# Gate slabs in two PSUM banks, GpSimd's low parts behind VectorE's remainders, branch slabs ahead of the last values

## The chip, the cores and the metric

The kernel runs on one core of a Trainium2 chip. The metric is the device time of one execution in microseconds (us). Three runs of the kernel before took 690.73, 691.91 and 694.3 us; their median is 691.91 us. All durations below come from one profiled execution of 691.4 us.

## The reference, cut to what matters

One decoder layer for 512 tokens and a model width of 1024, in float32:

```python
h = rms_norm(x, g_mix)
qa, ka, va, qb, kb, vb, ga, gb = split(h @ w_in)      # ga, gb: 1024 columns each
ya = moba_attention(qa, ka, va)                       # 8 heads, causal over 512 tokens
yb = swa_attention(qb, kb, vb, sinks)                 # 8 heads, window 128
merged = sigmoid(ga + b_a) * (ya @ w_branch_a) + sigmoid(gb + b_b) * (yb @ w_branch_b)
x = x + merged @ w_out
x = x + square(relu(rms_norm(x, g_ffn) @ w_ff1)) @ w_ff2
```

Every float32 operand of a matrix product is split into a high part and a low remainder, and each product is three matmuls (high by high, high by low, low by high).

## The kernel before, in words

**Slabs.** The weights are cut into slabs of 128 x 1024 values, numbered through the whole kernel: 18 for q, k and v, 16 for the gates (`G_GATE` = 18), 8 for the branches (`G_BRANCH` = 34), then the output projection and the FFN. SyncE's queue loads slab g into one of four raw buffers, once the low part of slab g - 4 is made (line 474). ScalarE makes the high part (`split_hi`, line 722) into one of two buffers, once TensorE has finished slab g - 2. GpSimd makes the low part (`split_lo`, lines 604 to 608, counter `w_lo_ready`). A gate slab or branch slab is 24 matmuls of 512 columns (8 contraction tiles by three products).

**The attention stage** goes in 32 steps. A step is one pair of heads and one tile of 128 queries; four steps are one pair of heads, from the longest row of keys to the shortest. Steps 0 to 15 are the window heads (at most 256 keys), steps 16 to 31 the causal heads (up to 512 keys). Each engine runs its own loop over the steps, with semaphores between them; the order within each loop is written out by hand.

- TensorE, step s (lines 1759 to 1776): the scores of a group of steps where one begins (they wait for the maxima of all steps before, `max_ready`), one half of gate slab s // 2 (`gate_part`; the first half in even steps, the second in odd ones), and in even steps the values of steps s - 4 and s - 3 (`values(s - 3)`), which wait for the turned probabilities of these two steps from ScalarE, VectorE and GpSimd.
- VectorE, step s (lines 1304 to 1323): in even steps `gate_scale((s - 2) // 2)` (line 1284), which reads the finished gate slab from its PSUM bank and counts `acc_read`; `reciprocals(s - 1)` (lines 1251 and 1254: a reciprocal and a scaling, both of 2 columns, after ScalarE's exponentials); `turned_lo(s - 3)` (line 1273, which waits for the values before and for the transposes); the maxima of step s (line 1243, after the scores); `parts_2(s - 1)` (line 1261: the two remainders of step s - 1, after GpSimd's `normalise`; counter `part_2_ready`); in steps 7, 11, 15 and so on `y_sums` (line 1294).
- GpSimd, step s (lines 658 to 671): `normalise(s - 1)` (line 629, after VectorE's scaling), `turned_lo(s - 3)` (line 640), in odd steps the low part of one gate or branch slab, in steps 9, 13, 17 and so on `y_lo` (line 646). In step 11 the low part comes first in the step instead.
- ScalarE, step s (lines 881 to 900): `turned_hi(s - 3)` (line 857), in even steps the high part of a slab (line 722), in steps 8, 12 and so on `y_hi` (line 878), then the exponentials of step s (line 838).
- SyncE's queue: two transposes per step (`turn`, line 520), issued as soon as a remainder is made, and between them the slab loads (line 475) and, in every second pair of steps, two loads of bias rows (line 486).

Gate slab 0 goes to bank 6 and every later one to bank 0 (`gate_bank`, line 411), so gate slab j waits until VectorE has read slab j - 1 (line 1749).

**The end of the stage** (lines 1798 to 1816). After step 31 TensorE runs the values of steps 28 and 29, then works on the last two steps, whose probabilities are turned by TensorE (`probs_transpose`) into banks 5 and 6 and copied out by ScalarE (line 847, which waits for the values before, since it writes over what they read) and VectorE (line 1279). The branch slabs lie between: slab n is a product of four tiles of the window heads (`branch_b`) and one of four tiles of the causal heads (`branch_a`), in two banks. ScalarE's loop makes, in step 32, first the copy of step 30 (line 847), then the high part of slab 35 (branch slab 1), then `y_hi(6)`; after its loop GpSimd makes `y_lo(6)` and then the low part of slab 35 (lines 672 and 673). The low part of slab 36 (branch slab 2) is VectorE's (line 1341), after the two products that read branch slab 0.

Of the kernel before, what the change touches and what calls it, by code (L numbers as in the profile page):

```python
# [42 lines left out]
G_GATE = N_QKV  # L43
G_BRANCH = G_GATE + N_GATE
# [39 lines left out]
STEPS = 4 * NH // 2  # L84
TURNED = STEPS - 2
# [9 lines left out]
def build(nc, x_t, slabs, params, table, onehot, tab_dram, out):  # L95
# [3 lines left out]
    with ctx:  # L99
# [9 lines left out]
        def sem(name):  # L109
            return ctx.enter_context(nc.semaphore(name))  # L110
# [37 lines left out]
        bank = [ctx.enter_context(nc.psum_tensor(f"bank{i}", [P, 512], F32)) for i in range(8)]  # L148
# [77 lines left out]
        acc_read = sem("acc_read")  # L226
# [25 lines left out]
        part_2_ready, pool_lo_ready = sem("part_2_ready"), sem("pool_lo_ready")  # L252
# [21 lines left out]
        def v_count(slab):  # L274
            return sum(kind == "v" for kind in QKV_KIND[:slab])

        def read(g):

            return g - N_QKV + 1
# [5 lines left out]
        def is_v(g):  # L285
            return QKV_KIND[g] == "v"
# [12 lines left out]
        def key_tiles(i, qt):  # L299

            nk = min(2, qt + 1) if i < 8 else qt + 1
            return qt + 1 - nk, nk
# [105 lines left out]

        def gate_bank(j):

            return bank[0] if j else bank[6]

        def branch_banks(n):

# [175 lines left out]
        def _(pool):  # L590
# [13 lines left out]
            def split_lo(g, count):  # L604

                pool.wait_ge(w_hi_ready, count)
                pool.tensor_tensor(w_lo[:, g % WS, :], w_raw[:, g % RAW, :],  # L607
                                   w_hi[:, g % WS, :].bitcast(F32), ALU.subtract).then_inc(w_lo_ready, 1)


            def qk_split_lo(g):

                t, n = QKV_TILE[g], qk_count(g)
                pool.wait_ge(qk_hi_ready, n + 1)
                pool.tensor_tensor(qk_lo[:, t, :], pre[n % 2], qk_hi[:, t, :].bitcast(F32),
                                   ALU.subtract).then_inc(qk_lo_ready, 1)

            def normalise(step):

                for u, i, e, qt in units(step):  # L620
                    n = P * key_tiles(i, qt)[1]
                    pool.wait_ge(rec_ready, rec_count(step))
                    to = probs[:, u % 4, 0:n]
                    if step < TURNED:
                        to = plane(parts_home(u), 0, n)
                        if step >= 2:

                            pool.wait_ge(turned[step % 2], turned_count(step - 2))
                    pool.tensor_scalar(to, probs[:, u % 4, 0:n], rec[:, u % 8:u % 8 + 1], 1.0,
                                       ALU.mult, ALU.mult).then_inc(probs_ready, 1)  # L630
# [25 lines left out]
                if s - 4 >= N_VA:  # L656
                    qk_split_lo(s - 4)
            for step in range(STEPS + 1):
                weights = G_GATE + 2 + (step - 3) // 2 if step >= 3 and step % 2 else None
                if step == STEPS // 2 - 5:  # L660
                    split_lo(weights, weights + 3)
                if step >= 1:
                    normalise(step - 1)
                if 0 <= step - 3 < TURNED:
                    turned_lo(step - 3)
                if step == 4:
                    qk_split_lo(LAST_Q)
                if weights and step != STEPS // 2 - 5:
                    split_lo(weights, weights + 3)
                if step >= 9 and step % 4 == 1:  # L670
                    y_lo(step // 4 - 2)
# [869 lines left out]
        def _(pe):  # L1541
# [50 lines left out]
            def qkv_read(g):  # L1592

                if g < N_VA:
                    pe.wait_ge(va_lo_ready, g + 1)
                elif is_v(g):
                    pe.wait_ge(pre_v_ready, v_count(g) + 1)
                else:
                    pe.wait_ge(pre_ready, qk_count(g) + 1)
# [102 lines left out]
            def lo_count(u):  # L1702

                return u // 2 + 1 if u < 2 * TURNED else u - TURNED + 1

            def probs_transpose(step):
                for u, i, e, qt in units(step):
                    pe.wait_ge(probs_ready, u + 1)
                    if step > TURNED:

                        pe.wait_ge(pt_lo_ready, lo_count(u - 2))
                    k0, nk = key_tiles(i, qt)
                    for j in range(nk):
                        r = P * (k0 + j)
                        last = pe.transpose(bank[5 + e][:, r:r + P], probs[:, u % 4, P * j:P * j + P], ident[:, :])
                    last.then_inc(pt_done, 1)

            def values(step):

                for (u, i, e, high), (_, _, _, low) in zip(units(step - 1), units(step)):  # L1720
                    pe.wait_ge(pt_hi_ready, 2 * step + 2)
                    pe.wait_ge(pt_lo_ready, lo_count(2 * step + 1))
                    pe.wait_ge(pool_lo_ready, min(step + 1, TURNED))
                    if high == QT - 1 and i >= 2:

                        pe.wait_ge(y_sum_ready, i - 1)
                    v = 0 if i < 8 else 1 + i // 2 - 4
                    of = {qt: set(range(key_tiles(i, qt)[0], sum(key_tiles(i, qt)))) for qt in (low, high)}
                    shared = sorted(of[low] & of[high])
                    work = [(r, low, 2) for r in shared] + [(r, qt, 1) for qt in (low, high)  # L1730
                                                            for r in sorted(of[qt] - set(shared))]
                    for r, qt, count in work:
                        at = e if count == 2 or qt == high else e + 2
                        slots, qs = slice(at, at + 2 * count - 1, 2), query_columns(qt, count)
                        keys = slice(P * r, P * r + P)
                        parts = (va_parts[:, r, v - 1, :, :] if v else vb_parts[:, r, :, :])[:, 2 * e:2 * e + 2, :]
                        both = parts.rearrange("p a d -> p (a d)")
                        pe.matmul(y_bank(e)[:, qs], both, pt_hi[:, slots, keys],  # L1738
                                  start=(count == 2 and r == shared[0]), stop=False, skip_group_check=True)
                        last = pe.matmul(y_bank(e)[0:HD, qs], parts[:, 0, :], pt_lo[:, slots, keys],  # L1740
                                         start=False, stop=((r, qt, count) == work[-1]), skip_group_check=True)
                    last.then_inc(values_done, 1)

            def gate_part(j, kts, stop):
                g = G_GATE + j
                if kts[0] == 0:
                    pe.wait_ge(w_lo_ready, g)
                    if j:
                        pe.wait_ge(acc_read, read(g - 1))
                    else:  # L1750
                        qkv_read(g - 5)
                last = slab_part(g, gate_bank(j), from_x, kts, kts[0] == 0, stop)
                if stop:
                    last.then_inc(slab_done, 1)
# [23 lines left out]
            def branch_b(n, kts=(0, 1, 2, 3)):  # L1778

                g = G_BRANCH + n  # L1780
                if kts[0] == 0:
                    pe.wait_ge(w_lo_ready, g)
                    if n == 0:
                        pe.wait_ge(acc_read, read(g - 1))
                    elif n == 1:
                        pe.wait_ge(max_ready, 2 * STEPS)
                    else:
                        pe.wait_ge(acc_read, read(g - 2))
                slab_part(g, branch_banks(n)[0], lambda kt: from_qk(Y_B + kt), kts, kts[0] == 0, kts[-1] == 3)

            def branch_a(n, kts):
                last = slab_part(G_BRANCH + n, branch_banks(n)[1], lambda kt: from_qk(Y_A + kt - 4), kts,
                                 kts[0] == 4, kts[-1] == 7)
                if kts[-1] == 7:
                    last.then_inc(slab_done, 1)


            values(STEPS - 3)
            probs_transpose(STEPS - 2)
            branch_b(0, (0, 1))  # L1800
            probs_transpose(STEPS - 1)
            branch_b(0, (2, 3))
            values(STEPS - 1)

            pe.wait_ge(max_ready, 2 * STEPS)
            pe.wait_ge(y_lo_ready, NH // 2 - 1)
            branch_a(0, [4, 5, 6])
            branch_b(1)
            pe.wait_ge(y_lo_ready, NH // 2)
            branch_a(0, [7])  # L1810

            pe.wait_ge(acc_read, read(G_BRANCH - 1))
            branch_a(1, [4, 5, 6, 7])
            for n in range(2, N_BRANCH):
                branch_b(n)
                branch_a(n, [4, 5, 6, 7])
# [163 lines left out]
```

## Time and profile before

| | |
|---|---|
| median of three runs | 691.91 us |
| the profiled execution | 691.4 us, of which the span on the core is 689.5 us |
| TensorE busy in the span | 655.0 us (95%) |
| VectorE, ScalarE, GpSimd busy | 545.6 (79%), 386.5 (56%), 345.2 (50%) us |
| mean granted TensorE clock | 0.995 of full speed |

The profile's page gives the busy share of each engine over the whole span; what a stage costs is read from views of a stretch: the sums of waits (who waited for whom), the timeline (start, duration, engine, line, operation, output <- input, and in brackets the idle time before it and what ended it), and busy time by stretch. The attention stage with the gate slabs lies between about 111 and 266 us; the branch slabs' first part follows until 283 us.

### The profile page before, as it was taken

Reading aid. Unit: us, or ns where it says so; the run is one execution under the profiler, and the core shown is the slowest. Engines: PE = TensorE matmul, PEld = TensorE weight load, DVE = VectorE, ACT = ScalarE, POOL = GpSimd, SP = SyncE. Lnnn points to the kernel's source line nnn. Section 1 sums busy time; section 2 is a strip of 40 time slices with the busy share of each in tenths; the row PEclk is TensorE's granted clock in tenths of the full one; section 3 lists DMA queues with packets and bytes.
Section 4 is the critical chain, followed back from the end, with each engine's and each line's share of the span. In section 5 each row is a group of like instructions: output and inputs, shape, how many; then the busy total and the mean of one; then the engine's idle time right before and its main releaser. Section 6 shows DMA issues by size and latency. Waiting matters only on the chain.

```text
span 689.5 us, 9557 instructions
## 1 busy us (share of the span) xinstructions
PE 655.0 (95%) x3076; PEld 538.7 (78%) x3076; DVE 545.6 (79%) x761; ACT 386.5 (56%) x686; POOL 345.2 (50%) x227
## 2 busy tenths in 40 slices
PE   9999999888788787999999999999999999999998
PEld 7888887666567566888887888888888888888886
DVE  6667998978777874787558978789787887978898
ACT  7568776665545555554778725355462544536360
POOL 1257666665466565344447624544353464535532
PEclk9999999999899999999999999999999999999999
DMA  8332323356655554445853141512224241321303
GB/s 314 98 116 82 105 93 100 86 123 130 140 129 131 121 135 111 135 146 185 235 138 107 61 154 61 183 61 91 96 82 156 61 156 60 117 94 31 122 1 122
DMA packets 66558, 80.48 MB, mean 117 GB/s; under 512 B 46379, under 2 KB 47659, under 8 KB 66524
## 3 DMA queue, kind: packets, MB, share of 16 engines
q1 hardware_dynamic: 57788, 77.44, 37.2%
q10 hardware_dynamic: 8736, 2.62, 2.0%
q8 instruction: 17, 0.28, 0.2%
q14 instruction: 17, 0.14, 0.1%
HBM read 67.27 MB, written 2.16 MB: 101 GB/s over the span
## 4 chain that ended last, share of the span: by engine, by line
PE 78%; DVE 8%; ACT 4%; issue 4%; POOL 2%; ACTq 1%; DMA 1%; SPq 0%; DVEq 0%; POOLq 0%
PE bank L1547 16%; PE bank L1549 16%; PE bank L1548 16%; PE bank L1857 7%; PE bank L1858 7%; PE bank L1855 7%; PE bank L1648 3%; DVE planes L1261 2%; POOL w_lo L607 2%; PE bank L1698 1%; PE bank L1738 1%; ACTq L928 1%; DVE store L1284 1%; DVE qk_lo_again L1261 1%; ACT store L937 1%
## 5 line engine op out<-in xcount | busy, mean ns | idle before, releaser
L607 POOL TENSOR_TENSOR w_lo<-w_raw,w_hi 128x1024 fp32r<-128x1024 f32 x77 | 192.7, 2507 | 223.0 <-ACT w_hi L722 200.9
L1547 PE MATMUL bank<-x_hi,w_hi 128*128 128x512 f32 x304 | 122.4, 403 | 26.9 <-DVE store L1284 25.4
L1547 PE MATMUL bank<-qk_hi,w_hi 128*128 128x512 f32 x320 | 125.0, 391 | 0.5 <-POOL w_lo L607 0.5
L1549 PE MATMUL bank<-qk_hi,w_lo 128*128 128x512 f32 x320 | 124.5, 389 | 0.0
L1548 PE MATMUL bank<-qk_lo,w_hi 128*128 128x512 f32 x320 | 124.5, 389 | 0.0
L1549 PE MATMUL bank<-x_hi,w_lo 128*128 128x512 f32 x304 | 119.7, 394 | 0.0
L1548 PE MATMUL bank<-x_lo,w_hi 128*128 128x512 f32 x304 | 119.4, 393 | 0.0
L722 ACT ACTIVATE w_hi<-w_raw 128x1024 fp32r<-128x1024 f32 x80 | 83.7, 1054 | 36.2 <-PE bank L1549 32.8
L1547 PEld LDWEIGHTS bank<-x_hi,w_hi 128*128 128x128 f32 x304 | 57.8, 190 | 44.3 <-issue 30.5
L1430 DVE SCALAR_TENSOR_TENSOR store<-bank,softmax,store 128x512 f32<-128x512 f32 x101 | 72.0, 742 | 23.7 <-PE bank L1858 23.7
L1858 PE MATMUL bank<-v_parts,x_lo 128*128 128x512 f32 (+1 forms) x218 | 84.4, 387 | 0.0
L1855 PE MATMUL bank<-v_parts,x_hi 128*128 128x512 f32 (+1 forms) x218 | 84.4, 387 | 0.0
L1547 PEld LDWEIGHTS bank<-qk_hi,w_hi 128*128 128x128 f32 x320 | 60.1, 188 | 13.7 <-issue 0.9
L1549 PEld LDWEIGHTS bank<-qk_hi,w_lo 128*128 128x128 f32 x320 | 60.1, 188 | 12.5
L1548 PEld LDWEIGHTS bank<-qk_lo,w_hi 128*128 128x128 f32 x320 | 60.1, 188 | 12.4
L1549 PEld LDWEIGHTS bank<-x_hi,w_lo 128*128 128x128 f32 x304 | 57.7, 190 | 12.6
L1548 PEld LDWEIGHTS bank<-x_lo,w_hi 128*128 128x128 f32 x304 | 58.0, 191 | 11.3
L973 ACT ACTIVATE v_parts<-qk_lo_again 128x1024 fp32r<-128x1024 f32 x21 | 21.5, 1055 | 57.3 <-DVE qk_lo_again L1373 45.9
L1855 PEld LDWEIGHTS bank<-v_parts,x_hi 128*128 128x128 f32 x218 | 40.9, 188 | 8.4
L1858 PEld LDWEIGHTS bank<-v_parts,x_lo 128*128 128x128 f32 x218 | 40.9, 188 | 8.3
L1857 PE MATMUL bank<-pt_hi,x_hi 128*128 128x512 f32 x120 | 46.7, 389 | 0.0
L838 ACT ACTIVATE probs<-probs,softmax 128x257 f32<-128x257 f32 (+5 forms) x64 | 33.2, 520 | 20.0 <-DVE softmax L1243 19.2
(182 smaller groups left out, 1227.6 us busy)
## 6 DMA issues: line engine op xcount, KB each, us to landing
w_raw<-slabs SPq DMA_DIRECT2D x80, 512.0 KB, 3.4
bias_m<-slabs SPq DMA_DIRECT2D x16, 512.0 KB, 3.5
qk_hi_again<-slabs SPq DMA_DIRECT2D x16, 512.0 KB, 5.0
store<-x_t SPq DMA_DIRECT2D x16, 256.0 KB, 4.1
bias_m<-tab_dram SPq DMA_DIRECT2D x8, 256.0 KB, 4.6
out<-store SPq DMA_DIRECT2D x7, 256.0 KB, 2.1
bias_m<-tab_dram SPq DMA_DIRECT2D x8, 128.0 KB, 4.3
plane_rows<-planes SPq DMA_TRANSPOSE x46, 2.6
```

The source lines that it names most:

```text
L607: pool.tensor_tensor(w_lo[:, g % WS, :], w_raw[:, g % RAW, :], w_hi[:, g % WS, :].bitcast(F32), ALU.subtract).then_inc(w_lo_ready, 1)
L722: act.activation(w_hi[:, g % WS, :], w_raw[:, g % RAW, :], ACT.Copy).then_inc(w_hi_ready, 1)
L838: act.activation(probs[:, u % 4, 0:n], probs[:, u % 4, 0:n], ACT.Exp, scale=-1.0, bias=neg[:, u % 8:u % 8 + 1], accum_out=den[:, u % 8:u % ...
L973: act.activation(high, from_, ACT.Copy).then_inc(unit_hi_ready, 1)
L1261: dve.scalar_tensor_tensor(out=plane(parts_home(u), 1, n), in0=probs[:, u % 4, 0:n], scalar=rec[:, u % 8:u % 8 + 1], in1=plane(parts_home( ...
L1430: dve.scalar_tensor_tensor(out=to, in0=product, scalar=factor(j, m), in1=to, op0=ALU.mult, op1=ALU.add).then_inc(ready, 1)
L1547: pe.matmul(out_, wh, xh, start=first, stop=False)
L1548: pe.matmul(out_, wh, xl, start=False, stop=False)
L1549: last = pe.matmul(out_, wl, xh, start=False, stop=end)
L1855: pe.matmul(to, u_high, high[:, p, cols], start=(opens and p == 0), stop=False, skip_group_check=True)
L1857: pe.matmul(to, u_high, low[:, p, cols], start=False, stop=False, skip_group_check=True)
L1858: last = pe.matmul(to, u_low, high[:, p, cols], start=False, stop=(p == 1), skip_group_check=True)
```

## The change

Gate slabs alternate between bank 6 (even) and bank 0 (odd), and slab j waits for the read of slab j - 2; the first two wait for the q, k and v slabs that held these banks. The first transposes into bank 6 at the end wait for the read of gate slab 14, the last one there. GpSimd makes the low part of a slab in every even step from 2 to 30 (before: in every odd step from 3 to 31), after `normalise` and `turned_lo`, and after a new wait for VectorE's remainders of the step before. At the end of the stage the order on TensorE changes.

```diff
         def gate_bank(j):
-            return bank[0] if j else bank[6]
+            return bank[0] if j % 2 else bank[6]
...
             for step in range(STEPS + 1):
-                weights = G_GATE + 2 + (step - 3) // 2 if step >= 3 and step % 2 else None
-                if step == STEPS // 2 - 5:
-                    split_lo(weights, weights + 3)
                 if step >= 1:
                     normalise(step - 1)
                 if 0 <= step - 3 < TURNED:
                     turned_lo(step - 3)
                 if step == 4:
                     qk_split_lo(LAST_Q)
-                if weights and step != STEPS // 2 - 5:
+                if step >= 2 and step % 2 == 0 and step < STEPS:
+                    weights = G_GATE + 2 + (step - 2) // 2
+                    pool.wait_ge(part_2_ready, 2 * min(step, TURNED))
                     split_lo(weights, weights + 3)
                 if step >= 9 and step % 4 == 1:
                     y_lo(step // 4 - 2)
...
                     if step > TURNED:
                         pe.wait_ge(pt_lo_ready, lo_count(u - 2))
+                    else:
+                        pe.wait_ge(acc_read, read(G_GATE + 14))
...
                 if kts[0] == 0:
                     pe.wait_ge(w_lo_ready, g)
-                    if j:
-                        pe.wait_ge(acc_read, read(g - 1))
+                    if j >= 2:
+                        pe.wait_ge(acc_read, read(g - 2))
                     else:
-                        qkv_read(g - 5)
+                        qkv_read((G_GATE - 5, G_GATE - 3)[j])
...
+            branch_b(0, (0, 1))
+            probs_transpose(STEPS - 2)
+            branch_b(0, (2, 3))
             values(STEPS - 3)
-            probs_transpose(STEPS - 2)
-            branch_b(0, (0, 1))
             probs_transpose(STEPS - 1)
-            branch_b(0, (2, 3))
+            branch_b(1)
             values(STEPS - 1)
 
             pe.wait_ge(max_ready, 2 * STEPS)
             pe.wait_ge(y_lo_ready, NH // 2 - 1)
             branch_a(0, [4, 5, 6])
-            branch_b(1)
+            pe.wait_ge(acc_read, read(G_BRANCH - 1))
+            branch_a(1, [4, 5, 6])
             pe.wait_ge(y_lo_ready, NH // 2)
             branch_a(0, [7])
-
-            pe.wait_ge(acc_read, read(G_BRANCH - 1))
-            branch_a(1, [4, 5, 6, 7])
+            branch_a(1, [7])
```

## Rows read from the trace of the kernel before

**Rows 1.** The page: the span of the profiled execution.

```profile
span 689.5 us, 9557 instructions
```

**Rows 2.** Sums of waits, 118.6 to 266.4 us: total us, times, longest us.

```profile
PE bank L1547 <- DVE store L1284: 25.4, 13, 2.5
...
DVE pt_lo L1273 <- PE bank L1740: 18.5, 12, 2.9
```

**Rows 3.** Busy time by stretch, cut where VectorE reads a gate slab; then clock, DMA.

```profile
118.70:135.71 17.01, 14.65 (x90) 11.76 (x90) 15.41 (x41) 12.41 (x39) 11.11 (x14) 1.00 0.40 87
135.71:145.31 9.60, 7.94 (x50) 6.43 (x50) 6.99 (x23) 4.68 (x17) 5.21 (x7) 1.00 0.69 147
145.31:155.25 9.94, 8.12 (x54) 6.69 (x54) 7.80 (x20) 7.25 (x22) 6.29 (x8) 1.00 0.33 87
155.25:163.44 8.19, 6.52 (x32) 5.23 (x32) 7.83 (x22) 4.17 (x15) 5.41 (x7) 1.00 0.73 165
163.44:174.19 10.75, 8.26 (x54) 6.76 (x54) 7.67 (x19) 7.24 (x22) 6.22 (x8) 1.00 0.49 83
174.19:185.38 11.19, 9.02 (x38) 6.85 (x38) 7.91 (x22) 5.16 (x18) 5.21 (x7) 0.85 0.81 150
185.38:196.90 11.52, 9.85 (x54) 8.00 (x54) 7.24 (x19) 5.89 (x15) 7.02 (x8) 0.85 0.30 77
196.90:206.71 9.81, 7.46 (x38) 5.72 (x38) 8.44 (x22) 4.53 (x14) 6.10 (x7) 1.00 0.94 207
206.71:217.42 10.71, 9.03 (x58) 7.53 (x58) 7.32 (x20) 6.78 (x17) 7.16 (x8) 1.00 0.34 82
...
258.57:266.35 7.78, 6.56 (x32) 5.24 (x32) 5.52 (x19) 4.31 (x13) 5.68 (x7) 1.00 0.78 176
266.35:283.08 16.73, 14.39 (x78) 11.99 (x79) 6.84 (x14) 9.91 (x17) 5.04 (x6) 1.00 0.23 65
```

**Rows 4.** Timeline of VectorE, steps 18 and 19.

```profile
196.90 0.68 DVE L1284 TENSOR_TENSOR store<-bank,r_all 128x512 f32<-128x512 f32 x1
...
198.60 1.46 DVE L1261 SCALAR_TENSOR_TENSOR planes<-probs,softmax,planes 128x384 f16<-128x384 f32 x2
...
201.59 0.43 DVE L1273 TENSOR_SCALAR pt_lo<-store 128x512 fp32r<-128x512 f16 x1 [1.24 <-PE bank L1740]
...
202.75 2.62 DVE L1261 SCALAR_TENSOR_TENSOR qk_lo_again<-probs,softmax,qk_lo_again 128x256 f16<-128x256 f32 x1
205.29 1.39 DVE L1294 TENSOR_TENSOR y_both<-bank,store 64x512 f32<-64x512 f32 x2
```

**Rows 5.** Timeline of GpSimd: the low parts of step 11 and of step 19.

```profile
157.68 2.55 POOL L607 TENSOR_TENSOR w_lo<-w_raw,w_hi 128x1024 fp32r<-128x1024 f32 x1
...
202.46 2.63 POOL L607 TENSOR_TENSOR w_lo<-w_raw,w_hi 128x1024 fp32r<-128x1024 f32 x1
```

**Rows 6.** Timeline of VectorE, step 11: the scaling.

```profile
158.41 1.85 DVE L1254 TENSOR_SCALAR softmax<-softmax 128x2 f32<-128x2 f32 x1
```

**Rows 7.** Timeline of ScalarE, step 20: the turned high parts of step 17.

```profile
206.50 0.94 ACT L857 ACTIVATE pt_hi<-plane_rows 128x384 fp32r<-128x384 f16 x2 [2.03 <-DMA plane_rows<-planes]
```

**Rows 8.** Timelines of the end of the stage: TensorE, ScalarE, GpSimd and VectorE.

```profile
268.69 0.36 PE L1738 MATMUL bank<-pt_hi,v_parts 128*128 128x256 f32 x1 [2.74 <-POOL pt_lo L640]
...
280.36 0.39 PE L1547 MATMUL bank<-qk_hi,w_hi 128*128 128x512 f32 x1
...
270.92 0.66 ACT L847 ACTIVATE pt_hi<-bank 128x256 fp32r<-128x256 f32 x2 [3.52 <-PE bank L1715]
...
273.13 1.29 POOL L646 TENSOR_TENSOR qk_lo<-y_both,qk_hi 128x512 fp32r<-128x512 f32 x1 [4.69 <-ACT qk_hi L878]
274.37 2.41 POOL L607 TENSOR_TENSOR w_lo<-w_raw,w_hi 128x1024 fp32r<-128x1024 f32 x1
...
281.77 1.22 DVE L1341 TENSOR_TENSOR w_lo<-w_raw,w_hi 128x1024 fp32r<-128x1024 f32 x1
```

**Rows 9.** Busy time by stretch where TensorE's clock fell (columns as in rows 3).

```profile
175.00:180.00 5.00, 4.99 (x18) 4.05 (x19) 2.26 (x10) 1.30 (x5) 2.35 (x5) 0.66 0.57 157
```

## The prediction

> **What bounds the kernel now.** The page gives the span, 689.5 us of an execution of 691.4 [rows 1]; the change touches only 118.7 to 283.1 us. Next, the sums of waits in the stage: TensorE waited 25.4 us, in 13 pieces, for VectorE to read a gate slab [rows 2]. That isn't yet a price: VectorE in turn waited 18.5 us for TensorE's values [rows 2]. So I cut the stage where VectorE begins to read a gate slab. Each stretch is a double step, and here TensorE is busy for only 6.5 to 9.9 us of 8.2 to 11.5 [rows 3]: neither engine bounds it, the loop through both does.
>
> The timeline of steps 18 and 19 shows the loop: read the slab, maxima and remainders until 200.06, scaling, a wait for the values, maxima, remainders, the sums of y, the next read at 206.71 [rows 4]. One duration stands out. The remainder of 256 columns at 202.75 took 2.62 us and ended with GpSimd's low part, which began at 202.46 and took 2.63 [rows 4, 5]; two of 384 columns took 1.46 together [rows 4]. VectorE held still for some 2 us while GpSimd subtracted. The same happened to a scaling of two columns (1.85 us, under the low part of step 11) [rows 5, 6].
>
> **Part 1: the low parts move.** Fifteen subtractions of about 2.5 us [rows 5] move from odd steps to even ones, behind the remainders. They remain; what changes is what stands under them. In the new place VectorE next waits for ScalarE's exponentials and then for the values (1.24 us idle in step 19 [rows 4]), so part of the lock falls into idle time. The scaling of the odd step will be held, and with it GpSimd's own `normalise`, which is queued behind the subtraction and feeds the next remainders. SyncE's slab loads wait for the low part four slabs back, done long before; the transposes keep their place behind the remainders.
>
> The trace has this arrangement once: in step 11 the low part already runs early, right after the even step's remainders. That double step (155.25 to 163.44) took 8.19 us, its neighbours 9.60 to 11.19 [rows 3].
>
> New lengths, along VectorE and GpSimd:
> - Double steps that end with the sums of y (6, 10, 14): about 2.7 until the remainders end (an estimate, under the 3.16 of the wider tiles below), 2.5 for the low part, 0.2 scaling, 1.8 for maxima and remainders, 1.4 for the sums: 8.6 from rows of like work [rows 4, 5]; the one measured took 8.19 [rows 3]. I take 8.5.
> - The others among the window heads (8, 12): no sums of y, but GpSimd's `y_lo` (1.3 us [rows 8]) competes with the second remainder: 7.6 if it wins, 8.8 if not. I take 8.2.
> - Causal heads, with sums (18, 22, 26): 3.16 until the remainders end (196.90 to 200.06 [rows 4]), then 2.5, 0.2, 1.7 and 1.4: 9.0.
> - Causal heads, without (16, 20, 24, 28): 8.65 (TensorE's second gate half then ends last) to 9.45 (the remainder behind `y_lo`). I take 9.1.
> - 118.70 to 135.71: no change. TensorE's one wait for a low part goes, but this low part now lies on VectorE's last q normalisation, and the maxima before the scores of step 4 come some 2 us later.
> - The last, 7.78 [rows 3]: 8.0, as GpSimd's low part now precedes a `normalise`.
>
> Sum: 17.0 + (3 x 8.5 + 2 x 8.2) + (4 x 9.1 + 3 x 9.0) + 8.0 = 130.3 us, against 147.65 (118.70 to 266.35 [rows 3]; the pair from 196.90 to 217.42 stands for three): **-17.3 us**. Bounds: -21 (every race with `y_lo` won), and about -8.5 if the lock costs the same in its new place and only the wait for the bank goes.
>
> **Part 2: two banks.** By themselves they free only the first half of a gate slab (12 matmuls, 2.7 us: 280.36 to 283.08 [rows 3, 8]) to run ahead; the values after it still wait for the turned parts of VectorE and GpSimd in that same step. In double steps with sums the held scaling ends last, so the banks give nothing; in the six others from step 8 on, the second gate half would end about 1.1 us later without them. So some 7 of the 17.3 need both edits together. The Trainium skill, page "TensorE: Matmul & The Clock Gate", section on how HAM oscillation bites, reports a matmul kernel to which PSUM double-buffering gave no further gain. By that the two banks would be worth nothing here; the rows do show a wait for the bank.
>
> **Part 3: the end of the stage.** Before, from the read of gate slab 15 (266.35) to branch slab 2 (283.08): 16.73 us [rows 3]. TensorE idled 2.74 us for GpSimd's turned part, then ran the values [rows 8]. After, counted from that read:
> - branch slab 0's first half waits for the read and ends at 2.2; the values' operands are ready at 2.3 (268.69 [rows 8]). Values and transposes took 2.2 (268.69 to 270.92 [rows 8]); they and the second half (1.4) end at 5.9. So the wait is filled, but the last values but one end 1.4 later.
> - ScalarE's copy of step 30 needs these values, and behind it on ScalarE stand the high part of slab 35 and `y_hi(6)`, behind that on GpSimd `y_lo(6)` and slab 35's low part: 270.92 to 276.78, 5.86 us [rows 8]. New end: 11.8. Before, TensorE had branch slab 0, the last values and nine matmuls of `branch_a` to run meanwhile. Now branch slab 1 is next in order, and needs just this low part: **TensorE idles nearly 6 us.**
> - Branch slab 1's half 2.7 (14.6), the last values about 0.8, an estimate as half of the others (15.4), 18 matmuls 4.1 (19.5), tile 7 of slab 0 0.7 (20.2).
> - Slab 36's low part ended 2.63 after tile 7 (280.36 to 282.99 [rows 8]); `branch_a(1)` used to cover that with 2.7 us, now with 0.7. Slab 2 begins at 22.9: **+6.2 us.**
> - TensorE's clock fell to the lower level (1.2 GHz; 0.66 granted on average from 175 to 180 us [rows 9]) after a gap of some 2.5 us, in one more place, and not after the other gaps of that length. At that level twelve matmuls lose up to 2.7 us; in a stretch like 175 to 180, 5 x 0.34 = 1.7. After a gap of 6 us I count 1.6; bounds 0 and 2.7.
>
> The Trainium skill, in the same section, holds that TensorE, left idle long enough, starts the next matmuls cold. By that rule the fall here is certain; by the two places among 13 gaps it would be worth 0.3.
>
> Part 3: **+7.8 us**, bounds +5 and +9. After slab 2 nothing changes but the start.
>
> **Sum.** 691.4 - 17.3 + 7.8 = 681.9; the execution lies 0.5 under the median, so 682.4 for the median.
>
> **Rivals.**
> 1. *The lock only moves.* The held scaling delays `normalise` and so the remainders by all that they gained: stage -8.5, end +7.8, 691.2. For it: the 1.85 us of the scaling [rows 6]. Against: 8.19 us in the very double step that has it [rows 3].
> 2. *TensorE becomes the bound.* If every race goes well, the double steps from 135.71 to 258.57 shrink to TensorE's busy time, 99.2 us together (the busy column of rows 3, the last pair three times) where I count 105.3: 676.3. Against: the chain through VectorE and GpSimd is longer than TensorE's work.
> 3. *Two banks are worth nothing* (the Trainium skill's rule above): 7 us of the stage's gain go, 689.4. Against: the 25.4 us [rows 2].
> 4. *Slower: the transposes become the bound.* Step 17's remainders ended at 200.06, and ScalarE still waited until 206.50 for their transpose [rows 4, 7], in a double step whose DMA share was 0.94 [rows 3]; bias and slab loads stand ahead in the queue. The new 9.0 us allow 6.9 us for it. There are seven such double steps; each us beyond adds seven. To end slower by more than 3.5 us the landing must pass 8.8 us; at 9.5 the kernel takes 700. Against: the same bytes move, and the next double step's share is 0.34.
>
> **How the numbers follow.** The forecast (678 to 686) has 0.60, rival 1 0.14, rival 2 0.13, rival 3 0.05, rival 4 0.08. The range takes in rivals 1 and 3 and half of rival 2's spread: 676 to 691.5. About 0.5%, 3.5 us, is what a measurement can tell from no change. Faster by more, under 688.4: the forecast, rival 2 and the lower edges of 1 and 3, 0.78. Within: 0.14. Slower: 0.08.
>
> **What would show it.** Right: the low parts begin just behind an even step's remainders; no remainder is stretched except behind `y_lo`, while scalings take about 2 us; double steps take 8.2 to 9.1 us; the waits of TensorE for the gate read nearly vanish; before branch slab 1 TensorE waits 5 to 6 us for GpSimd's low part, and about 2 before slab 2. Wrong: double steps near 9.8 (rival 1), ScalarE waiting longer for transposes (rival 4), or no long wait before branch slab 1.

## The result, and the profile after

The changed kernel takes 689.19 us (median of 20 runs, 686.66 to 692.33), the kernel before 692.83 us (median of 20 runs): a ratio of 0.9948, with a 95% interval of 0.9931 to 0.9966. That is 3.6 us less, where 9.5 were forecast. The profiled execution took 690.13 us, 1.3 under the one of before.

First the double steps, cut as in [rows 3] where VectorE begins to read a gate slab, then the end up to branch slab 2. Columns as there; the clock is the last but two.

```profile
span 688.3 us, 9574 instructions
```

```profile
118.51:135.44 16.93, 15.30 (x94) 12.66 (x95) 16.66 (x40) 11.08 (x36) 11.53 (x14) 1.00 0.40 88
135.44:143.85 8.41, 7.89 (x52) 6.43 (x51) 7.61 (x22) 6.00 (x21) 5.27 (x7) 1.00 0.62 139
...
160.46:171.40 10.94, 8.54 (x50) 7.23 (x49) 5.13 (x19) 6.10 (x20) 6.05 (x8) 0.84 0.55 103
171.40:179.84 8.44, 8.44 (x43) 6.38 (x42) 8.08 (x22) 5.32 (x17) 5.28 (x7) 1.00 0.81 191
179.84:190.41 10.57, 9.08 (x51) 7.46 (x51) 6.53 (x19) 5.92 (x16) 7.43 (x8) 0.84 0.48 94
190.41:199.59 9.18, 8.94 (x45) 6.75 (x44) 9.04 (x22) 5.16 (x13) 5.88 (x7) 1.00 1.03 205
...
254.51:281.80 27.29, 19.31 (x78) 15.51 (x78) 6.92 (x14) 9.90 (x17) 4.94 (x5) 0.81 0.14 41
```

The stage (118.51 to 254.51) fell from 147.65 to 136.0 us, by 11.65 where 17.3 were forecast. Most double steps came out as forecast (8.41 for 8.5, 8.44 for 8.5, 9.18 for 9.0). Two did not: 10.94 and 10.57 us for 8.2 and 9.1, both with the clock at 0.84. The end grew from 16.73 to 27.29 us, by 10.6 where 7.8 were forecast.

The sums of waits from 111 to 290 us: the wait for the gate read is gone from the top (25.4 us in [rows 2]), and transposes stand in its place (`planes` turned into `plane_rows` by DMA).

```profile
ACT pt_hi L856 <- DMA plane_rows<-planes: 20.2, 9, 3.4
...
POOL planes L629 <- DMA plane_rows<-planes: 14.2, 4, 4.1
...
PE bank L1740 <- POOL pt_lo L640: 12.3, 11, 2.4
```

One of the two bad double steps in the timelines of VectorE, ScalarE, GpSimd and TensorE, and then, by stretch, what followed:

```profile
153.87 0.90 DVE L1260 SCALAR_TENSOR_TENSOR planes<-probs,softmax,planes 128x256 f16<-128x256 f32 x2
...
162.81 0.72 ACT L856 ACTIVATE pt_hi<-plane_rows 128x256 fp32r<-128x256 f16 x2 [3.39 <-DMA plane_rows<-planes]
...
162.94 0.74 POOL L629 TENSOR_SCALAR planes<-probs,softmax 128x128 f16<-128x128 f32 x2 [4.10 <-DMA plane_rows<-planes]
163.66 0.40 POOL L640 TENSOR_SCALAR pt_lo<-plane_rows 128x256 fp32r<-128x256 f16 x1
...
164.31 0.35 PE L1740 MATMUL bank<-pt_hi,v_parts 128*128 128x256 f32 x1 [2.40 <-POOL pt_lo L640]
```

```profile
164.50:168.20 3.70, 3.70 (x30) 3.58 (x29) 0.69 (x3) 2.71 (x10) 3.45 (x4) 0.54 0.18 37
```

The remainders of step 9 end at 154.77. Their transpose lands at 162.81, 8.0 us later, and three things stood waiting for it: ScalarE's high part, GpSimd's scaling (it writes the buffer that the transpose reads) and, behind that scaling, the low part without which TensorE can't run the values. TensorE idled 2.40 us, and over the next 3.70 us its granted clock was 0.54.

SyncE's queue shows what went ahead of that transpose: the two bias tables, a 512 KB gate slab, and only then four transposes, those of the odd step 9 first.

```profile
154.62 1.06 SPq L486 DMA_DIRECT2D bias_m<-tab_dram  x2
155.72 0.43 SPq L475 DMA_DIRECT2D w_raw<-slabs  x1
156.31 5.24 SPq L520 DMA_TRANSPOSE plane_rows<-planes  x4
```

The end, in the timelines of TensorE, ScalarE and GpSimd, and then by stretch:

```profile
255.35 0.47 PE L1546 MATMUL bank<-qk_hi,w_hi 128*128 128x512 f32 x1 [1.84 <-DVE store L1283]
...
263.15 0.63 PE L1717 MATMUL bank<-ident,probs 128*128 128x128 f32 x2 [1.08 <-DVE pt_lo L1278]
267.99 0.79 PE L1546 MATMUL bank<-qk_hi,w_hi 128*128 128x512 f32 x1 [4.20 <-POOL w_lo L607]
281.80 0.50 PE L1546 MATMUL bank<-qk_hi,w_hi 128*128 128x512 f32 x1 [1.83 <-DVE w_lo L1340]
...
262.71 1.06 ACT L721 ACTIVATE w_hi<-w_raw 128x1024 fp32r<-128x1024 f32 x1
...
265.59 2.34 POOL L607 TENSOR_TENSOR w_lo<-w_raw,w_hi 128x1024 fp32r<-128x1024 f32 x1
```

```profile
256.80:260.20 3.40, 3.40 (x11) 2.83 (x10) 0.00 (x0) 0.00 (x0) 0.00 (x0) 0.51 0.00 0
260.20:267.99 7.79, 2.48 (x20) 1.99 (x18) 1.24 (x4) 3.74 (x7) 3.56 (x2) 0.94 0.00 0
267.99:273.00 5.01, 5.01 (x12) 3.94 (x13) 0.00 (x0) 0.00 (x0) 0.00 (x0) 0.50 0.34 105
```

The chain is the one forecast: slab 35's high part late on ScalarE (262.71), its low part on GpSimd from 265.59, TensorE idle 4.20 us before branch slab 1, then 1.83 before branch slab 2. But the clock fell twice, not once, the first time after a gap of 1.84 us.

Two theories, then. Mine: the forecast's loop through VectorE and GpSimd is right, the late odd transposes broke it in the stage, and the clock cost more at the end than I counted. The rival: the stage can't go faster for a reason in the loop itself (the remainders behind `y_lo`, or the lock of VectorE by GpSimd in its new place), and the end costs little.

### The profile page after: what moved, and what is told of

It reads as the page before. It is cut to its first block, busy times and chain, and to the rows that moved or that the text cites. A ratio compares the mean times of both kernels' runs of the same rounds, so it can differ in the third digit from the quotient of the medians.

```text
span 688.3 us, 9574 instructions
## 1 busy us (share of the span) xinstructions
PE 660.2 (96%) x3076; PEld 542.4 (79%) x3076; DVE 546.5 (79%) x761; ACT 386.4 (56%) x686; POOL 345.3 (50%) x227
## 4 chain that ended last, share of the span: by engine, by line
PE 73%; DVE 6%; DMA 6%; ACT 5%; issue 5%; POOL 3%; ACTq 1%; SPq 1%; POOLq 0%; DVEq 0%
PE bank L1546 15%; PE bank L1548 14%; PE bank L1547 14%; PE bank L1857 7%; PE bank L1860 7%; PE bank L1859 7%; DMA plane_rows<-planes 5%; PE bank L1647 3%; POOL w_lo L607 2%; DVE planes L1260 1%; ACTq L927 1%; ACT store L936 1%; DVE probs L1242 1%; ACT w_hi L721 1%; PE bank L1697 1%
## 5 line engine op out<-in xcount | busy, mean ns | idle before, releaser
L1546 PE MATMUL bank<-qk_hi,w_hi 128*128 128x512 f32 x320 | 126.6, 396 | 8.3 <-POOL w_lo L607 4.7
L1548 PE MATMUL bank<-qk_hi,w_lo 128*128 128x512 f32 x320 | 126.0, 394 | 0.0
L1547 PE MATMUL bank<-qk_lo,w_hi 128*128 128x512 f32 x320 | 125.9, 394 | 0.0
L1548 PE MATMUL bank<-x_hi,w_lo 128*128 128x512 f32 x304 | 118.6, 390 | 0.0
```

The source lines that it names most:

```text
L1546: pe.matmul(out_, wh, xh, start=first, stop=False)
L1547: pe.matmul(out_, wh, xl, start=False, stop=False)
L1548: last = pe.matmul(out_, wl, xh, start=False, stop=end)
```

## The experiments

Ratios are to runs of the kernel before on the same chip, with 95% intervals.

### Each part alone

**Everything but the end.** The changed kernel, with the order of before in the last lines of TensorE's list:

```diff
-            branch_b(0, (0, 1))
-            probs_transpose(STEPS - 2)
-            branch_b(0, (2, 3))
             values(STEPS - 3)
+            probs_transpose(STEPS - 2)
+            branch_b(0, (0, 1))
             probs_transpose(STEPS - 1)
-            branch_b(1)
+            branch_b(0, (2, 3))
             values(STEPS - 1)
...
```

> The changed kernel with the order of before at the end of the stage (branch slabs 0 to 2 behind the last values), two banks and moved low parts kept. Theory (the end costs about 10 us, since TensorE stands idle before the branch slabs and its clock falls): 679 to 681 us, a ratio to before of 0.980 to 0.984, and the time from the gate read of step 30 to branch slab 2 is back near 17 us. Rival (the end costs little, and what the stage gained was hidden anyway): 687 to 691 us, ratio 0.991 to 0.998.

Measured: 680.65 us, 0.9796 (0.9772 to 0.982). Without its new end the change would have gained 2.0%, not 0.5%: the end costs 1.5%, some 10.5 us. In the trace (an execution of 682.88 us, 2.2 over the median) the stage takes 137.6 us (136.0 in the changed kernel) and the end 18.36 in place of 27.29:

```profile
118.60:256.20 137.60, 121.03 (x692) 97.04 (x692) 114.68 (x300) 84.88 (x245) 92.02 (x111) 0.98 0.64 137
256.20:274.56 18.36, 15.87 (x79) 13.48 (x79) 6.84 (x14) 9.91 (x17) 4.87 (x5) 0.91 0.16 49
```

**The end alone.** The kernel before, with only the new order (the same lines the other way round).

> The kernel before with only the new order at the end (branch slabs ahead of the last values). Theory (the end costs by itself): 6 to 10 us more than before, 699 to 703 us, ratio 1.009 to 1.015. Rival (the end only costs when the stage ran faster before it): no change, ratio 0.997 to 1.003.

Measured: 704.08 us, 1.0146 (1.0126 to 1.0166), as theory had it. The cost doesn't hang on what came before: stage 148.10 us, end 24.61.

```profile
118.50:266.60 148.10, 120.89 (x692) 96.73 (x692) 113.49 (x298) 84.85 (x245) 91.84 (x111) 0.98 0.59 126
266.60:291.21 24.61, 16.62 (x78) 13.43 (x78) 7.02 (x14) 9.90 (x17) 5.03 (x6) 0.86 0.14 44
```

**The two banks alone.** The kernel before with the lines of `gate_bank`, `gate_part` and `probs_transpose` from the change.

> The kernel before with only the second bank for gate slabs; low parts and the end as before. Theory (the lock-step of remainder, low part and value matmuls stays, so the wait moves from the gate slab to the values): 0 to 7 us less, ratio 0.990 to 1.000. Rival (the 25.4 us of waits for the gate read go whole): about 667 us, ratio 0.963.

Measured: 688.39 us, 0.9911 (0.9891 to 0.993): 6 us, the upper part of the theory's span, and far from the whole 25.4. The stage took 143.6 us.

**The low parts alone.** The kernel before with GpSimd's list from the change.

> The kernel before with only GpSimd's gate low parts a step earlier, behind the remainders; one bank and the end as before. Theory (the low part no longer stands between the remainder of the turned rows and the values): 5 to 9 us less, 683 to 688 us, ratio 0.987 to 0.993. Rival (the wait for the single bank then ends the same step, nothing gained): ratio 0.997 to 1.003.

Measured: 683.42 us, 0.9834 (0.9806 to 0.9862): 11.5 us, more than either theory gave. In the trace the stage took 140.2 us, but it is the trace of an execution of 687.12 us, 3.7 over the median. This one edit alone is faster than the whole change.

### The end: waits or clock

**Slab 35 early.** The whole change, with slab 35's high part ahead of `probs_t_hi(30)` on ScalarE and its low part ahead of `y_lo(6)` on GpSimd:

```diff
+                if step == STEPS:
+                    split_hi(G_GATE + 2 + (step - 2) // 2)
                 if step - 2 >= TURNED:
                     probs_t_hi(step - 2)
...
-            y_lo(NH // 2 - 2)
             split_lo(G_BRANCH + 1, G_BRANCH + 4)
+            y_lo(NH // 2 - 2)
```

> The changed kernel whole, but with branch slab 1's high part ahead of the turned high part of step 30 on ScalarE and its low part ahead of the last but one y low part on GpSimd. Theory (of the 10 us that the new end costs, 4.2 are TensorE's wait for this low part and 2.5 the clock's fall after it): 5 to 7 us less than the changed kernel, 682 to 685 us, ratio 0.984 to 0.988. Rival (another wait takes its place, the values of step 31 or the y sums): 687 to 691 us, ratio 0.991 to 0.997.

Measured: 683.46 us, 0.9852 (0.9827 to 0.9878), as theory had it. The gap of 4.20 us is gone and the end takes 20.28 us, still above the 18.36 of the old order:

```profile
255.05:275.33 20.28, 16.50 (x78) 13.44 (x78) 7.01 (x14) 10.12 (x17) 4.96 (x5) 0.92 0.18 56
```

**The gaps filled.** The whole change, with 26 matmuls whose result nobody reads:

```diff
+            def fill(count):
+
+                pe.wait_ge(max_ready, 2 * STEPS)
+                for n in range(count):
+                    pe.matmul(bank[1][:, :], w_hi[:, G_BRANCH % WS, 0:P], x_hi[:, n % KT, :], start=True, stop=True)
+
+            pe.wait_ge(w_lo_ready, G_BRANCH)
+            fill(8)
             branch_b(0, (0, 1))
...
             probs_transpose(STEPS - 1)
+            fill(18)
             branch_b(1)
```

> The changed kernel whole, plus 26 matmuls of 128x512 whose result is not used, in TensorE's two gaps at the end: 8 ahead of branch slab 0 and 18 ahead of branch slab 1, where it stood idle for 1.8 and 4.2 us. Theory (a gap costs twice: the idle time, and after it some microseconds at the lower clock): the clock stays high and some 4 us come back, 683 to 687 us, ratio 0.986 to 0.991. Rival (the clock's fall is hidden behind the other engines): no change, 688 to 691 us, or slower by the added 6 us where they are not hidden.

Measured: 688.32 us, 0.9917 (0.9894 to 0.994). The clock stays at 1.00 through the whole end, which takes 23.11 us in place of 27.29:

```profile
256.23:268.21 11.98, 10.71 (x56) 8.34 (x54) 2.36 (x7) 4.68 (x9) 4.97 (x5) 1.00 0.14 49
268.21:279.34 11.13, 9.29 (x44) 7.49 (x44) 4.53 (x7) 5.22 (x8) 0.00 (x0) 1.00 0.15 47
```

The fill itself holds nothing up: behind its 18 matmuls TensorE still waits 0.17 us for the same low part.

```profile
268.21 0.50 PE L1546 MATMUL bank<-qk_hi,w_hi 128*128 128x512 f32 x1 [0.17 <-POOL w_lo L607]
```

So in the two traces the clock's share of the end is 4.2 us, and the waits' share is 23.11 - 16.73 = 6.4. Over all runs only about 2 us came back (0.9948 to 0.9917, with intervals that just overlap): by ratio just outside my span, by time inside the rival's 688 to 691 us. That the fill keeps the clock up in the end is shown; that the fall costs 4 us in a typical execution is not.

### The stage: the loop or the transposes

**Odd transposes ahead of the slab.** The change with the old end, and on SyncE's queue the bias tables and the slab issued one step later, so that they stand behind the odd step's transposes and ahead of the even step's:

```diff
-                step = 2 * (g - G_GATE) - 9
-                if 3 <= step < STEPS:
-                    for of in range(0 if step == 3 else step - 2, min(step, TURNED)):
+                step = 2 * (g - G_GATE) - 8
+                if 4 <= step <= STEPS:
+                    for of in range(0 if step == 4 else step - 2, min(step, TURNED)):
                         turn(of)
```

> The changed kernel with the end of before (as the first run), and on SyncE's queue the two bias tables and the gate slab of a double step issued behind the transpose of the odd step, not between the even and the odd one. Theory (the odd step's transpose lands late because it shares the DMA engines with the slab issued just before it; the values then wait for the low part of it, and TensorE's clock falls in such a gap): the waits for plane_rows shrink, no stretch of a double step over 10.2 us is left, 3 to 5 us less than the first run: 675 to 678 us, ratio 0.973 to 0.977. Rival (a transpose takes its time whatever goes with it, or the even one is late in its place): ratio 0.978 to 0.984, as the first run.

Measured: 675.51 us, 0.9726 (0.9711 to 0.9741), 0.7% under the same kernel with the slab first (0.9796), as theory had it. The stage, all of it, and the two double steps that had been bad:

```profile
119.04:249.07 130.03, 118.08 (x692) 94.37 (x692) 122.31 (x298) 85.50 (x246) 92.25 (x111) 1.00 0.64 141
...
160.07:168.07 8.00, 7.04 (x50) 5.78 (x49) 6.60 (x19) 4.70 (x18) 5.56 (x8) 1.00 0.71 170
...
176.52:185.13 8.61, 8.01 (x53) 6.58 (x53) 7.85 (x19) 4.96 (x15) 6.12 (x8) 1.00 1.02 193
```

ScalarE's high part of step 9 now runs at 158.93 without a wait, 4.6 us after that step's remainders (they end at 154.38; 8.0 us in the changed kernel):

```profile
153.48 0.90 DVE L1260 SCALAR_TENSOR_TENSOR planes<-probs,softmax,planes 128x256 f16<-128x256 f32 x2
...
158.93 0.71 ACT L856 ACTIVATE pt_hi<-plane_rows 128x256 fp32r<-128x256 f16 x2
```

The waits for transposes shrink from 20.2 and 14.2 us (20.9 and 16.8 in the first run, which has the same end) to one line:

```profile
ACT pt_hi L856 <- DMA plane_rows<-planes: 5.2, 5, 2.4
```

What is left are even transposes, now late in their place, as the rival had it: that of step 14 holds ScalarE for 2.37 us, without making a double step long.

The time of a transpose, from issue to landing, is given by the view of its tile; the two of step 9, first in the changed kernel, then in this one:

```profile
L520 SPq DMA_TRANSPOSE plane_rows<-planes x2: 1188/1192/1195, 156.3 to 157.7; - x2
DMA to landing us min/median/max: 5.1/5.1/5.1
```

```profile
L520 SPq DMA_TRANSPOSE plane_rows<-planes x2: 1188/1188/1188, 154.6 to 156.0; - x2
DMA to landing us min/median/max: 2.4/2.4/2.4
```

They were issued 1.5 and 2.9 us after the remainders' end (154.77) with the slab first, 0.3 and 1.6 us after it (154.38) without, and then took 5.1 us and 2.4. So the later issue is 1.3 us of the delay, and the longer way from issue to landing 2.7.

The Trainium skill, page "DMA: Bandwidth & Descriptors", section "Two DMAs through the same engine are not ordered", says that within one queue of one DMA engine descriptors start in order. The rows are in line with it: issued behind the slab, the transpose of step 9 landed 8.0 us after its remainders; issued ahead of it, within 4.6. Whether the 2.7 us go to the order in the queue or to sharing the engines was not tried apart.

**Remainders and `y_lo` kept apart.** The change with the old end, and one wait more on GpSimd:

```diff
                 if step >= 9 and step % 4 == 1:
+                    pool.wait_ge(part_2_ready, 2 * min(step, TURNED))
                     y_lo(step // 4 - 2)
```

> The changed kernel with the end of before (as the first run), and GpSimd's y low part made to wait for the step's remainders, as the gate low part does. Theory (remainder and y low part slow each other where they run together, 1.78 us in place of some 1.0, and that is on the path in 6 double steps): 1 to 2 us less than the first run, ratio 0.976 to 0.979. Rival (GpSimd's next scaling then starts later by what the remainder gained): ratio 0.979 to 0.984.

Measured: 681.02 us, 0.9805 (0.9788 to 0.9821), no better than without the wait. The ratio is the rival's: keeping the two apart gains nothing that the runs show, and the stage of the run above reached its forecast length with the race left in. The rival's mechanism isn't shown: in the trace the double steps 20, 24 and 28, where the two meet, are shorter than in the first run (8.90, 9.38 and 8.94 us for 9.68, 9.79 and 9.50). The wait was tried only with the late transposes.

**The early odd transposes without the change.**

> The kernel before with only SyncE's order changed: bias tables and gate slab behind the odd step's transpose. Theory (before, the values are held by the gate read and the low parts behind it, and a late transpose is mostly hidden): 0 to 2 us less, ratio 0.996 to 1.000. Rival (the late transposes cost the kernel before as much as the changed one): 4 to 6 us less, ratio 0.991 to 0.994.

Measured: 690.85 us, 0.9965 (0.9946 to 0.9984): about 2.4 us, between the theory's span and the rival's, and nearer to the theory's. Before, the transposes cost little.

**The same with one bank.** Low parts moved, odd transposes early, one bank, old end.

> The kernel with the moved low parts and the odd transposes ahead of the slab, but one bank for the gate slabs and the end of before. Theory (with one bank TensorE still waits for the gate read in each double step, about 1 us, so the early transposes gain little here): ratio 0.978 to 0.983. Rival (the second bank is worth nothing once the low parts and the transposes are early): as the kernel with two banks, 0.971 to 0.975.

Measured: 684.91 us, 0.9877 (0.9854 to 0.99), no gain over the moved low parts alone (0.9834), if anything a loss. The two stages, first that of the low parts alone (the execution of 687.12 us), then this one, with its wait for the gate read and the last but one of its double steps:

```profile
118.50:258.70 140.20, 122.36 (x692) 97.86 (x692) 110.92 (x299) 84.57 (x245) 89.88 (x111) 0.96 0.62 132
```

```profile
118.50:258.80 140.30, 123.63 (x692) 99.07 (x692) 119.27 (x299) 84.69 (x245) 90.28 (x111) 0.95 0.58 131
...
PE bank L1546 <- DVE store L1283: 14.7, 13, 1.9
...
239.52:251.03 11.51, 10.64 (x58) 8.68 (x58) 7.62 (x19) 4.64 (x14) 6.75 (x8) 0.85 0.53 136
```

With one bank the stage takes 140.3 us and with two 130.0. The early transposes give nothing to the moved low parts without the second bank, and the second bank gives 10 us with them (by the runs too: 0.9877 to 0.9726). Of the 10.3 us between the two traces, 7.4 lie in the four double steps in which the granted clock is 0.82 to 0.85 with one bank and 1.00 with two (three of them take 11.5 us for 9.5): the wait for the gate read is short, about 1.1 us each time, and most of what the bank brings in these traces goes with the clock.

### Further on

**The last gap.** In the fastest kernel so far TensorE still waits 3.32 us for the low part of step 29, which stands on GpSimd behind the scaling of step 31, and the clock falls after it. One swap puts the low part first:

```diff
+                if step == STEPS:
+                    turned_lo(step - 3)
                 if step >= 1:
                     normalise(step - 1)
-                if 0 <= step - 3 < TURNED:
+                if 0 <= step - 3 < TURNED - 1:
                     turned_lo(step - 3)
```

> The kernel with two banks, moved low parts, the end of before and the odd transposes ahead of the slab (0.9726), plus one swap on GpSimd: the turned low part of step 29 ahead of the scaling of step 31. Theory (the last gap, 3.32 us ahead of the values of step 29, shrinks by 1.5 us and TensorE's clock does not fall after it): 2 to 3.5 us less, 672 to 674 us, ratio 0.967 to 0.970. Rival (the high part of the same step holds the values as long): ratio 0.971 to 0.974.

Measured: 673.98 us, 0.9727 (0.9704 to 0.9749). The gap shrinks (before the swap, then after it), it is VectorE's low part and not the high part that now ends it, and the clock stays at 1.00 behind it (0.65 over 4.89 us before the swap). But the ratio is that of the kernel without the swap, and the rival's: a gain isn't shown.

```profile
251.41 0.35 PE L1740 MATMUL bank<-pt_hi,v_parts 128*128 128x256 f32 x1 [3.32 <-POOL pt_lo L640]
```

```profile
250.24 0.36 PE L1742 MATMUL bank<-pt_hi,v_parts 128*128 128x256 f32 x1 [2.13 <-DVE pt_lo L1274]
```

**A third order of the end**, with slab 35 early as above:

```diff
+            branch_b(0, (0, 1))
             values(STEPS - 3)
             probs_transpose(STEPS - 2)
-            branch_b(0, (0, 1))
-            probs_transpose(STEPS - 1)
             branch_b(0, (2, 3))
+            probs_transpose(STEPS - 1)
+            branch_b(1, (0, 1))
             values(STEPS - 1)
...
-            branch_b(1)
+            branch_b(1, (2, 3))
```

> As the run with the swap on GpSimd, and a third order of the end: the first half of branch slab 0 ahead of the values of step 29, its second half between the transposes, and half of branch slab 1, whose parts are made early, ahead of the values of step 31. Theory (a part of a branch slab ahead of the values gains if it only fills a gap that is there anyway and waits for nothing of its own): 1 to 2 us less than with the swap alone, ratio 0.965 to 0.968. Rival (what goes ahead is missing later as cover for the y sums and y low part): ratio 0.968 to 0.972.

Measured: 673.21 us, 0.9719 (0.9695 to 0.9744), the rival's ratio, and again not to be told from the two before it. Three kernels, then, beat both that of before and the changed one, by 2.7 to 2.8% over before; which of the three is fastest is open.

## Why the prediction was wrong

**The stage: a third loop was left out.** Forecast, changed kernel, and the kernel with early odd transposes, by the first step of the double step (us):

| first step | forecast | changed | odd transposes early |
|---|---|---|---|
| 2 and 4 | 17.0 | 16.93 | 16.92 |
| 6 / 8 / 10 | 8.5 / 8.2 / 8.5 | 8.41 / 7.91 / 8.70 | 8.42 / 6.99 / 8.70 |
| 12 / 14 | 8.2 / 8.5 | 10.94 / 8.44 | 8.00 / 8.45 |
| 16 / 18 / 20 | 9.1 / 9.0 / 9.1 | 10.57 / 9.18 / 9.50 | 8.61 / 9.47 / 9.49 |
| 22 / 24 | 9.0 / 9.1 | 9.16 / 9.91 | 9.17 / 9.47 |
| 26 / 28 / 30 | 9.0 / 9.1 / 8.0 | 9.17 / 9.48 / 7.70 | 9.17 / 9.47 / 7.70 |
| sum | 130.3 | 136.0 | 130.0 |

The terms along VectorE and GpSimd held to 0.3 us in sum, with the clock at 1.00 throughout, once the odd transposes came early. Part of that is luck: double step 8 came 1.2 us under its term, and six of the wide ones 0.2 to 0.5 over.

What failed is the sentence "the transposes keep their place behind the remainders", which priced them at nothing, and the case against rival 4: "the same bytes move, and the next double step's share is 0.34". Bytes and shares over a whole double step say nothing of one transfer that is issued behind a slab. The transposes hardly got slower: from the end of the remainders of steps 9 and 13 to ScalarE's use of them it took 6.8 and 7.5 us in the kernel before (the rows below) and 8.0 and 7.5 in the changed one. There they had been nearly hidden in double steps of mostly 10 to 11 us, as the run with only the early transposes confirms; in double steps of 8.2 to 9.1 us they ended last.

```profile
157.07 0.91 DVE L1261 SCALAR_TENSOR_TENSOR planes<-probs,softmax,planes 128x256 f16<-128x256 f32 x2
164.75 0.72 ACT L857 ACTIVATE pt_hi<-plane_rows 128x256 fp32r<-128x256 f16 x2 [1.94 <-DMA plane_rows<-planes]
...
176.02 0.91 DVE L1261 SCALAR_TENSOR_TENSOR planes<-probs,softmax,planes 128x256 f16<-128x256 f32 x2
184.39 0.72 ACT L857 ACTIVATE pt_hi<-plane_rows 128x256 fp32r<-128x256 f16 x2 [1.02 <-DMA plane_rows<-planes]
```

The rival looked at the wrong double steps: its 6.9 us were for the wide tiles, where the changed kernel took 6.3, 7.3 and 6.3 (steps 17, 21 and 25), and most of the harm was done by the window heads, for which it gave no figure. ScalarE's wait of 2.03 us for a transpose stood in [rows 7]; it should have made this rival part of the forecast, not 0.08 beside it. Of the 5.7 us missing, 4.2 lie in the two double steps where the wait was followed by the clock's fall.

Rivals 1 and 2 fell by the same run: the double steps 6 to 28 took 105.4 us (241.37 - 135.96), where the forecast had 105.3 and rival 2 had 99.2, and the stage fell by 17.6 us, not by rival 1's 8.5.

**The low parts and the banks.** Right in kind: the low parts begin behind the remainders, the stretched remainders are gone except behind `y_lo`, the scalings beside the low parts take about 2 us, and the wait for the gate read has all but vanished. The low parts alone gave 11.5 us where the forecast's 17.3 less 7 left 10.3. The 7 that were to need both edits depend on the transposes: on top of the low parts the second bank gave 10.5 us with early transposes (0.9877 to 0.9726), and 2.6 us, not clear of noise, with late ones (0.9834 to 0.9796). The race with `y_lo`, the open point of the sum, was lost in three wide double steps (20, 24 and 28: 9.47 to 9.49 us, the 9.45 of the prediction) and not in the fourth (16: 8.61, for 8.65). Of step 20's two remainders, in the run with early transposes, the second meets `y_lo` (201.89 to 203.62):

```profile
201.50 0.96 DVE L1260 SCALAR_TENSOR_TENSOR qk_hi_again<-probs,softmax,qk_hi_again 128x512 f16<-128x512 f32 x1
202.39 1.78 DVE L1260 SCALAR_TENSOR_TENSOR qk_lo_again<-probs,softmax,qk_lo_again 128x512 f16<-128x512 f32 x1
```

**Rival 3** (two banks worth nothing, after the Trainium skill, "TensorE: Matmul & The Clock Gate", section on HAM oscillation) fell: 0.9911 for the banks alone, and 10 us of stage with the transposes early. The Trainium skill's case there was another kernel.

**The end: the clock's term was too small.** The waits' term was 6.2 and measured 6.4 with the clock held up, and by the steps forecast: in that trace branch slab 1 begins 11.98 us after the gate read (11.8 forecast) and branch slab 2 at 23.11 (22.9). In the changed kernel the 4.20 us before branch slab 1, with 1.08 ahead of the last transposes, and 1.83 before branch slab 2 are the two waits named. The clock's term was 1.6, and the trace has 4.2: I counted one fall after one gap, and there were two, worth 1.7 and 2.5 (3.40 us at 0.51 and 5.01 us at 0.50), each within the 2.7 that I gave as the bound of one. The sum, +7.8 with an upper bound of 9, was passed by the 10.6 of the trace and the 1.5% (10 us) of the runs.

**Together.** Both misses have one sign: 5.7 in the stage and 2.8 at the end make up, to 0.3 us, the distance from the 9.5 us forecast to the 1.3 of the profiled pair. The medians differ by more, 3.6 us: executions of one kernel differ by some us, and with them the clock (17 runs of the kernel before, beside a later experiment: 691.4 to 691.8 us at a mean granted clock of 0.995, 693.4 to 696.3 at 0.990 or less), and the profiled execution of before is one of the short ones. The 689.19 us lie inside the range, but the gain is no more than the 0.5% that a measurement can tell from no change.

## What to carry to other kernels

When a loop over two engines is shortened, list every other loop through the same step, transfers on a queue among them, and give each its own time from issue to landing; a mean share of the DMA engines doesn't price a transfer that stands behind a big load. Issue the transfer that somebody needs soon ahead of the load that is needed late. Moving independent work ahead of dependent work pays only if its own operands are ready: count what stands in front of them on every queue, and price a TensorE gap twice, once as idle time and once as the clock behind it.

## What was not expected of the hardware

- TensorE's clock fell to the lower of its two levels (0.51 granted over 3.4 us) after a gap of only 1.84 us at the end of the stage. It stayed at 1.00 after the gap of 1.83 us before branch slab 2, in the changed kernel and in that with the filled gaps, and after one of 2.13 us in the kernel with the swap on GpSimd. The length of the last gap doesn't settle it.
- A transpose of 256 columns took from 4.6 us or less to 8.0 us between the end of its input and its use, by its place before or behind two bias tables and a 512 KB slab among SyncE's issues: from issue to landing 2.4 us in the one place and 5.1 in the other.
- A late transpose held GpSimd 4.10 us, since the scaling writes the buffer that the transpose still reads: the wait came back to VectorE's remainders from behind, and not only forward to the values.
